# Weighted one-hots by scalar-tensor-tensor, and every third group's second one-hots on GpSimd

**Profile.** How to read it: one execution, slowest core, us unless ns; L and a number is a source line. 1 busy time by engine, 2 the same in 40 slices (tenths; PEclk the granted TensorE clock), 3 DMA queues, 4 the chain that set the end, 5 groups by cost and what they waited for, 6 DMA issues and landing times.

```text
span 3531.8 us, 39374 instructions
## 1 busy us (share of the span) xinstructions
PE 3028.3 (86%) x13812; PEld 2296.1 (65%) x13812; DVE 2032.4 (58%) x2878; ACT 1345.1 (38%) x2042; POOL 2326.8 (66%) x1216
## 2 busy tenths in 40 slices
PE   9999999995544511287999999999999999999998
PEld 7888878884221200155555558888888888888887
DVE  8998265229999999888765632222323223435444
ACT  6777576442100000154100014444444444445553
POOL 2021667886677787775545518888788778878665
PEclk9999999998776855699999999999999999999999
DMA  7455544668999999998999965555555555555445
GB/s 233 135 149 145 176 138 157 212 202 343 363 409 419 417 420 388 419 402 275 337 410 406 408 238 179 173 173 178 167 179 173 173 168 178 174 185 179 149 145 171
DMA packets 251645, 878.28 MB, mean 249 GB/s; under 512 B 30528, under 2 KB 33728, under 8 KB 217664
## 3 DMA queue, kind: packets, MB, share of 16 engines
q1 hardware_dynamic: 171424, 450.75, 39.7%
q0 software_dynamic: 76288, 421.30, 29.9%
q10 hardware_dynamic: 3744, 3.77, 0.3%
HBM read 868.38 MB, written 2.10 MB: 246 GB/s over the span
## 4 chain that ended last, share of the span: by engine, by line
PE 69%; DVE 12%; POOL 8%; DMA 5%; issue 3%; DVEq 2%; ACT 1%; ACTq 0%
PE products L779 42%; PE products L2456 11%; PE products L1657 7%; POOL arena L2248 7%; DVE arena L2258 5%; DMA arena<-peer_down_in,arena 3%; POOL arena L2299 1%; DVE arena L2405 1%; PE products L3019 1%; DMA arena<-up_left_in,arena 1%; PE products L1348 1%; PE products L1322 1%; PE products L2342 1%; PE products L1433 1%; PE products L2981 1%
## 5 line engine op out<-in xcount | busy, mean ns | idle before, releaser
L738 POOL TENSOR_TENSOR weights_low<-arena,weights_high 128x1024 fp32r<-128x1024 f32 x484 | 1185.9, 2458 | 396.3 <-ACT weights_high L726 382.2
L726 ACT ACTIVATE weights_high<-arena 128x1024 fp32r<-128x1024 f32 x588 | 621.5, 1059 | 963.1 <-PE products L779 841.0
L779 PE MATMUL products<-weights_high,input_high 128*128 128x512 f32 x2352 | 950.7, 404 | 15.0 <-DVE weights_low L738 13.3
L779 PE MATMUL products<-weights_low,input_high 128*128 128x512 f32 x2352 | 920.8, 391 | 0.0
L779 PE MATMUL products<-weights_high,input_low 128*128 128x512 f32 x2352 | 918.3, 390 | 0.0
L2258 DVE SCALAR_TENSOR_TENSOR arena<-arena 128x2048 f32<-128x2048 f32 x256 | 577.6, 2288 | 39.4 <-DMA arena<-peer_down_in,arena 38.1
L2248 POOL DMA_INDIRECT arena<-peer_down_in,arena x256 | 472.6, 1846 | 160.6 <-DVE arena L2258 86.2
L779 PEld LDWEIGHTS products<-weights_high,input_high 128*128 128x128 f32 x2352 | 443.1, 188 | 104.0 <-DVE weights_low L738 15.2
L779 PEld LDWEIGHTS products<-weights_low,input_high 128*128 128x128 f32 x2352 | 442.3, 188 | 96.2
L779 PEld LDWEIGHTS products<-weights_high,input_low 128*128 128x128 f32 x2352 | 443.7, 189 | 85.8 <-issue 0.2
L2299 POOL DMA_INDIRECT arena<-up_left_in,arena x224 | 293.5, 1310 | 246.0 <-DVE arena L2308 161.2
(11 more groups left out here) (395 smaller groups left out, 4131.1 us busy)
## 6 DMA issues: line engine op xcount, KB each, us to landing
arena<-dsa_in SPq DMA_DIRECT2D x320, 512.0 KB, 3.6
arena<-w_in_in SPq DMA_DIRECT2D x128, 512.0 KB, 3.8
arena<-up_right_in SPq DMA_DIRECT2D x128, 448.0 KB, 6.8
arena<-mla_wide_in SPq DMA_DIRECT2D x88, 512.0 KB, 3.6
arena<-w_attn_o_in SPq DMA_DIRECT2D x32, 512.0 KB, 3.8
arena<-w_out_in SPq DMA_DIRECT2D x32, 512.0 KB, 3.8
arena<-peer_w_query_in SPq DMA_DIRECT2D x32, 512.0 KB, 6.8
arena<-dsa_w_out_in SPq DMA_DIRECT2D x32, 512.0 KB, 3.6
```

Of the source, the lines that this page charges most:

```text
L726: nc.scalar.activation(w_hi[:, u % RING, :, at], ring[:, u % RING, :, at], ACT.Copy).then_inc(hi_made, 1)
L738: ops.tensor_tensor(w_lo[:, u % RING, :, at], ring[:, u % RING, :, at], w_hi[:, u % RING, :, at].bitcast(F32), op=ALU.subtract).then_inc(l ...
L779: mm = nc.tensor.matmul(PS[:, bank(b) + t, 0:width], x[:, x0 + n, at], y, start=n == 0 and m == 0, stop=n == len(parts) * PK - 1 and m == 2)
```

**Old kernel.**

- median of three runs: 3531.61 us (3531.53 to 3532.39)
- profiled execution, its own time: 3533.61 us
- its span: 3531.8 us
- PE busy: 3028.3 us (86%)
- DVE (VectorE) busy: 2032.4 us (58%)
- ACT (ScalarE) busy: 1345.1 us (38%)
- POOL (GpSimd) busy: 2326.8 us (66%)
- weighted one-hots, L2405: 140 of them, from 1612.8 to 1702.6 us
- one weighted one-hot, L2405 (128 columns): 342 ns median
- one scalar-tensor-tensor of 192 columns, L1982: 359 ns mean
- one scalar-tensor-tensor of 1152 columns, L2308: 1418 ns mean
- second one-hots, L2400: 35 of them, from 1612.2 to 1701.2 us

**Computes.**

```python
cand_idx = (i1[..., :, None] * N_KEYS + i2[..., None, :])     # expert = i1 * 128 + i2
...
def token_block(args):
    hb, ib, gb = args
    u_sel = jnp.take(expert_down, ib, axis=0)
    act = jnp.einsum('tkd,td->tk', u_sel.astype(jnp.float32), hb.astype(jnp.float32))
    w = gb * jax.nn.gelu(act, approximate=False)
    v_sel = jnp.take(expert_up, ib, axis=0)
    return jnp.einsum('tk,tkd->td', w, v_sel.astype(jnp.float32))
```

**Modification.** From group 29 on, each of the four weighted one-hots of a group (128 x 128) is made by scalar_tensor_tensor instead of tensor_scalar with two scalars; the weight is read as a broadcast tensor operand. For groups 32, 35, ..., 62 (eleven groups) the second one-hots, one comparison of 128 x 512 on VectorE before, are made by GpSimd in four comparisons of 128 x 128, placed between its gathers of up rows; TensorE waits for them by a semaphore of their own.

```diff
+POOL_GROUPS = list(range(TILE_GROUPS, GROUPS, 3))
+UPS_OF_GROUP = {EARLY_UPS + 2 * middle_pair(g) + k: g for g in range(FIRST_FREE_GROUP, GROUPS)
+                if middle_pair(g) is not None for k in range(2)}
...
-            nc.vector.tensor_tensor(hots[:, g % 2, 1], iota.unsqueeze(1).to_broadcast([P, GROUP, P]),
-                                    picks_t[:, 1, t, GROUP * b:GROUP * (b + 1)].unsqueeze(2).to_broadcast([P, GROUP, P]),
-                                    op=ALU.is_equal)
+            if g not in POOL_GROUPS:
+                nc.vector.tensor_tensor(hots[:, g % 2, 1], iota.unsqueeze(1).to_broadcast([P, GROUP, P]),
+                                        picks_t[:, 1, t, GROUP * b:GROUP * (b + 1)].unsqueeze(2).to_broadcast([P, GROUP, P]),
+                                        op=ALU.is_equal)
             for c in range(GROUP):
                 n = GROUP * b + c
-                w = nc.vector.tensor_scalar(hots[:, g % 2, 0, c], iota, picks_t[:, 0, t, n:n + 1], picks_t[:, 2, t, n:n + 1],
-                                            ALU.is_equal, ALU.mult)
+                w = nc.vector.scalar_tensor_tensor(out=hots[:, g % 2, 0, c], in0=iota, scalar=picks_t[:, 0, t, n:n + 1],
+                                                   in1=picks_t[:, 2, t, n:n + 1].to_broadcast([P, P]),
+                                                   op0=ALU.is_equal, op1=ALU.mult)
             w.then_inc(hots_made, 1)
+
+        def mark_second(pool, g):
+
+            t, b = divmod(g, TILE_GROUPS)
+            if g == POOL_GROUPS[0]:
+                pool.wait_ge(iota_in, 16)
+                pool.wait_ge(picks_here, 1)
+            pool.wait_ge(spread_made, g - 1)
+            for c in range(GROUP):
+                n = GROUP * b + c
+                h = nc.gpsimd.tensor_scalar(hots[:, g % 2, 1, c], iota, picks_t[:, 1, t, n:n + 1], None, ALU.is_equal)
+            h.then_inc(seconds_made, 1)
...
         def spread_group(pe, g):
 
             pe.wait_ge(hots_made, g + 1)
+            if g in POOL_GROUPS:
+                pe.wait_ge(seconds_made, POOL_GROUPS.index(g) + 1)
...
+            marks = list(POOL_GROUPS)
             for m in range(EARLY_UPS, len(UPS)):
+                _, _, before = UP_TABLE[m]
+                while marks and before in UPS_OF_GROUP and UPS_OF_GROUP[before] >= marks[0] - 1:
+                    mark_second(pool, marks.pop(0))
                 load_up(pool, m)
```

More of the change, by code:

```diff
@@ L682, in program @@
         picks_turned, picks_here = sem("picks_turned"), sem("picks_here")
-        hots_made, hots_weighted = sem("hots_made"), sem("hots_weighted")
+        hots_made, hots_weighted, seconds_made = sem("hots_made"), sem("hots_weighted"), sem("seconds_made")
         spread_made, spread_read = sem("spread_made"), sem("spread_read")
```

**Estimate beforehand.** VectorE was taken to set the pace in the last groups; 6.6 us from weighted one-hots and 6.7 from moved comparisons gave 13 us at most, about half kept, some 6 us: 3525.5 us, range 3517 to 3533.

**Effect.** The kernel now needs 1.2% more time.

The changed kernel took 3573.93 us (median of four runs, 3567.82 to 3581.16) beside 3532.00 us for the kernel before: a ratio of 1.0117, 95% interval 1.0104 to 1.0129. It is 42 us slower, where 6 us less was forecast. The profiled execution took 3581.16 us, its span is 3579.4 us, 47.6 us more than the span before. Of the fifteen runs of the kernel before that stand beside the first four experiments, two took 4211 and 4729 us at a lower granted clock (0.73 and 0.64); ratios and intervals are taken from the other runs.

A forecast was written before the change was run, and what follows sets the result against it.

The forecast's parts named there:

- VectorE set the pace: Chain of the end, around 1655 us: runs through VectorE's adds and one-hots, two groups with one add taking 4.77 us.
- A scalar-tensor-tensor of 128 columns at about 290 ns: Weighted one-hots: 290 ns drawn from 359 ns for 192 columns and 1418 for 1152, some 50 ns less each.
- The 6.6 us to be saved: Weighted one-hots, 33 groups paced by VectorE (31 to 63): saving from some 50 ns less per one-hot.
- Four small comparisons on GpSimd in 1.2 to 2 us: GpSimd's second one-hots: probable time of four comparisons, estimated without a row, pushing some gathers back.
- its idle 1.28 us: GpSimd's idle time ahead of the gather that waits for TensorE's sum of a pair.
- half of the 13 us would stay: Last groups: at most 13 us together, 6.6 from weighted one-hots and 6.7 from eleven moved comparisons; some 6 us stays.
- VectorE waiting for gathers once two groups take less than 4.3 to 4.5 us: Last groups: below that period VectorE waits for gathered rows; the change alone would bring about 3.95 us.
- 3.5 + 5.6 = 9.1 us: Gather waiting for TensorE's pair sum: starts 3.5 us after that pair's add, lands 5.6 us after its issue.
- the 9.9 us: Time from a pair's add to the add two pairs on, which wants the gathered rows; leaves under 1 us.
- The strongest way to the other side: GpSimd's comparisons take 3.2 us a group, delaying a gather and TensorE beyond the 0.6 us saved: 3538 us; no separate chance.
- the dense products follow directly: After the last group dense products run back to back, so what this stretch loses the end should lose.

The follow-up runs named there:

- the first four experiments: Scalar-tensor-tensor alone 3535.91 us; from the changed kernel, GpSimd's comparisons alone 3567.12, one of four comparisons 3551.32, comparisons earlier in the queue 3545.11; kernel before 3534.19.

**Why the prediction was wrong.**

**The main cause.** GpSimd's comparisons for every third group stand on the path of TensorE, and GpSimd and TensorE take turns instead of working side by side. TensorE waited eleven times for GpSimd, 35.4 us in all, where before it had waited 11.6 us for VectorE's one-hots, and its spread began 0.10 us after GpSimd's comparisons had ended. With GpSimd's part of the change alone the kernel took 3567.1 us, beside 3534.2 without the change; with the scalar-tensor-tensor alone it took 3535.9. The forecast had VectorE set the pace, and put nothing on TensorE's wait for GpSimd.

**A scalar-tensor-tensor of 128 columns at about 290 ns, some 50 less than before: wrong, and the first step that failed.** It was drawn from one row of 192 columns and one of 1152, which had other operands. It took 347 ns, the tensor-scalar 342, and four spanned 1.13 us in place of 1.11. The 6.6 us to be saved were nothing (ratio 1.0007, interval 0.9997 to 1.0017). Why this one is slower than those rows say stays open.

**Four small comparisons on GpSimd in 1.2 to 2 us, set against its idle 1.28 us, so that half of the 13 us would stay: wrong.** The cost was an estimate with no row of that operation behind it. They took 2.36 to 3.84 us. This alone didn't turn the sign: with only one comparison of each four made and the others left out, 0.62 to 0.99 us and so shorter than what the forecast had for four, the kernel was still 17 us slower than without the change. A GpSimd comparison takes 0.59 us when VectorE is idle, so four are 2.36 us, for work that held VectorE for 0.61 us. The GPSIMD Engine Reference in the Trainium skill (section 3.1, Elementwise — side-by-side cycle accounting) has GpSimd 1.96 times slower than VectorE in a two-input add of 2048 fp32 columns. Here the factor is nearly 4 (2.36 against 0.61 us), for four small one-input pieces against one wide comparison.

**What was left out, and made most of the loss: TensorE's wait, by the comparisons' place in the queue.** The forecast's sum asked which gather they would push back, not who waits for them. GpSimd takes its queue in order. For an odd group the comparisons stand behind the two gathers that refill the buffers of the pair of rows consumed two groups back, and the first of those starts only when TensorE's sum of that pair is done. Then TensorE can't spread this group until the comparisons end, VectorE can't refill the one-hot buffer (it waited 32.4 us, where before it set the pace), and GpSimd waits for TensorE's next sum (51.3 us, 28.4 before). The turns add up: two gathers, four comparisons, spread, sum, and again. Six groups took 23.0 us against 14.3. With the same comparisons set earlier in the queue, the waits fell from 35.4 to 5.9 us, and 22 of the 33 us came back.

**How much is length and how much is place.** With one comparison of four left, the time was 3551.3 us: a loss of 17 us. With all four, but each set ahead of gathers it had stood behind, 3545.1 us: a loss of 11 us. The whole change lost 33 to 42 us. Of these, 33 us were lost by GpSimd's part alone, in whose trace all eleven groups took 2.39 to 2.48 us; the profile of the changed kernel that took 3581 us has four groups of 3.72 to 3.84 us, held up by VectorE's adds. So neither length nor place alone is the cause; long work costs so much because of where it stands, and the place costs so much because the work is long. The two shares overlap, so they can't be added.

**VectorE waiting for gathers once two groups take less than 4.3 to 4.5 us: hardly put to the test.** In the changed kernel's trace two groups took 7.7 us on average. By the forecast's own 3.5 + 5.6 = 9.1 us for two periods the limit is 4.55 us; the 9.9 us that it set beside them held one period of 5.1 us. VectorE waited 7.3 us for rows in the changed kernel. Where the comparisons were moved ahead of gathers, it waited 13.9 us up to the dense products, against 1.4 before; the 12.5 us more are about what was still lost. So work on GpSimd does push gathers back, as the forecast said.

**The strongest way to the other side was the right one, mis-sized.** It said 3.2 us per group on GpSimd, and 3538 us: the length is about right (2.4 to 3.8 us), but it charged each of the eleven groups about 0.6 us of net loss. The profile charges 46.3 / 11 = 4.2 us.

**TensorE's clock fell with the waits, and its share stays open.** From 1621 us to the dense products it was granted at 0.85 of 2.4 GHz on average, 1.00 before: some of the stretch ran at 1.2 GHz after waits of up to 5 us. At the lower level the eight matmuls of a spread took 2.05 us in place of 1.16, and a sum 4.05 in place of 2.10. Of the 46.3 us lost, 28.8 are TensorE idle and 17.5 are its matmuls taking longer. Yet when transposes kept TensorE at work, it was granted 0.98, a spread was back at 1.13 us and a sum at 2.10, and the kernel took 3569.2 us beside 3568.3: TensorE's work without the transposes was 68 us up to the dense products, 79 beside it, and the time so gained was waited away. In that trace five of GpSimd's groups took about 1.0 us more than beside it, so a share of some 5 us, an estimate from these rows, may be hidden there; it isn't shown. The other 30 us or so were lost with the clock held.

**The loss was passed on undiminished.** The forecast had the dense products follow directly, and that held: they began 46.3 us later and took the same 327.98 us.

**What to carry to other kernels.**

Before work goes to an engine that looks idle, look at what it is waiting for: GpSimd was idle because its next gather needed TensorE, so work queued behind that gather begins late, and an engine that needs the result then waits for both. List the new consumer (here TensorE) and the time it has from when the producer may start, in program order, to when the result is wanted; a saving of 0.6 us isn't worth a wait of 2.4 us. When an engine waits longer, look also at whether its own work slows down: here 17.5 of 46.3 us were matmuls at the lower clock. And take the cost of a short instruction from a row with the same shape and kinds of operands, or measure it: two longer ones of another form missed the whole gain.

**What the runs showed of the hardware.**

A GpSimd comparison that begins while VectorE's 1152-column add runs is held up until about the end of the add. Four comparisons took 2.36 us while VectorE was idle, and 3.72 us when an add of 1.42 us began in their midst: 2.36 + 1.42 = 3.78. The longest single one took 1822 ns. The Trainium skill, SBUF — State Buffer (Who interferes with whom), says that a VectorE instruction with two SBUF inputs contends with a GpSimd instruction that reads SBUF; by that rule the trace agrees. VectorE's short one-hots felt it too: four spanned 1.36 us beside GpSimd's comparisons, and 1.13 without.

A comparison that was already under way when the add began was mostly spared. In another trace of the changed kernel an add also began in the midst of four comparisons, 0.15 us into the last one, and they took 2.54 us; none of its 44 comparisons was over 879 ns:

```profile
1687.26 2.54 POOL L2423 TENSOR_SCALAR arena<-arena 128x128 f32<-128x128 f32 x4
1689.35 1.42 DVE L2311 SCALAR_TENSOR_TENSOR arena<-arena 128x1152 f32<-128x1152 f32 x1 [0.81 <-DMA arena<-up_left_in,arena]
```

```profile
L2423 POOL TENSOR_SCALAR arena<-arena x44: 592/638/879, 1625.8 to 1730.1; 128x128 f32<-128x128 f32 x44
```

So some 0.2 us in the start of an add decide over more than 1 us on GpSimd. Where exactly the limit lies stays open: with the comparisons moved ahead of gathers, the first one of a group took up to 2146 ns although the add began 0.25 us after it.

The same program settles into different rhythms by such encounters. In the first trace of the changed kernel the comparisons alternated between some 2.4 and 3.7 us and six groups took 23.0 us; in the other all took 2.54 to 2.65 us and six groups took 20.4 us (from 1677.16 to 1697.52), and its span was 3561.8 us against 3579.4. The changed kernel's runs spread over 3567.8 to 3581.2 us in the first set and 3563.5 to 3568.7 in the second, the kernel before over 3531.5 to 3534.7 and 3533.5 to 3535.5. The two sets were run apart and perhaps on different chips, so what picks the rhythm stays open.
